# One transpose for both heads of a unit in attention blocks 0 to 7

### What is the reference?

```python
for i in range(lp // Q_BLOCK):                 # blocks of 128 queries
    ...
    z = jnp.einsum('bhqd,bhkd->bhqk', qb, kb).astype(jnp.float32) * scale
    ...
    log_keep = jnp.where(mask, jax.nn.log_sigmoid(-z), 0.0)
    log_stick = lax.cumsum(log_keep, axis=3, reverse=True) - log_keep
    w = jnp.where(mask, jnp.exp(jax.nn.log_sigmoid(z) + log_stick), 0.0)
    outs.append(jnp.einsum('bhqk,bhkd->bhqd', w.astype(v.dtype), vb))
```

### Which lines change?

In blocks 0 to 7 the weights of the second head are written right behind those of the first (each takes 128 (kb + 1) columns), and one transpose with twice the columns, issued behind the second head, turns both. It counts on the semaphore of the second head; TensorE waits for that one alone, and GpSimd, for either head, waits for it before it writes unit u + 2. In even units the second head's weights move from the tile FB to X by this. Blocks 8 to 16 stay as they were.

```diff
--- before.py
+++ after.py
@@ -109,6 +109,8 @@
 
 
 LAG = 3
+
+TWO_HEADS = 8
 
 SHARES = (0.0, 0.065, 0.2, 0.345, 0.965)
 
@@ -188,6 +190,9 @@
         spread(of(*SHARES[3:5]), late)
         return steps
 
+    def turned_with(self, u, hh):
+        return 1 if self.units[u][0] < TWO_HEADS else hh
+
     def slabs_by_unit(self):
         slabs = {self.unit_of['u', 16, None] - 2: [0], self.unit_of['mix', 4, 3] - 2: [1]}
         for k in range(2, 16):
@@ -298,8 +303,12 @@
             o = (u - len(PLANS[l].units)) % 3 * 2 * STICK_N
             return Xt[0:nq, o:o + 2 * STICK_N].rearrange("p (h c) -> p h c", h=2)
 
-        def weights(u, hh, nq):
-
+        def weights(l, u, hh, nq):
+
+            kb = PLANS[l].units[u][0]
+            if kb < TWO_HEADS:
+                o = W0 + (u + 1) % 2 * W_N
+                return Xt[0:nq, o:o + W_N // 2].bitcast(BF16)[:, 128 * (kb + 1) * hh:128 * (kb + 1) * (hh + 1)]
             if u % 2 == 0 and hh == 1:
                 return FB[0:nq, 2 * WT_N:2 * WT_N + W_N]
             o = W0 + ((u + 1) % 2 * 2 + hh) * (W_N // 2)
@@ -307,6 +316,9 @@
 
         def wt(u, hh, kbs, nq):
 
+            if kbs <= TWO_HEADS:
+                o = (u + 1) % 2 * WT_N + hh * kbs * nq
+                return FB[:, o:o + kbs * nq].rearrange("p (k t) -> p k t", t=nq)
             o = (u + 1) % 2 * WT_N + hh * (WT_N // 2)
             return FB[:, o:o + kbs * nq].rearrange("p (k t) -> p k t", t=nq)
 
@@ -512,7 +524,7 @@
                 kb, hp = PLANS[l].units[u]
                 nq = KB[kb][1] - KB[kb][0]
                 pe.wait_ge(act_done, ('v', l, kb))
-                for hh in range(2):
+                for hh in {PLANS[l].turned_with(u, hh) for hh in range(2)}:
                     pe.wait_ge(w_turned[u % 2][hh], (l, u, hh))
                 bank(4)
                 for n in range(kb + 1):
@@ -1269,8 +1281,9 @@
 
                         pool.wait_ge(dve_done, ('left', l, u, hh))
                         if u >= 2:
-                            pool.wait_ge(w_turned[u % 2][hh], (l, u - 2, hh))
-                        e.tensor_tensor(out=weights(u, hh, nq)[:, 0:n], in0=stick(l, u, nq)[:, hh, 0:n],
+                            with_ = plan.turned_with(u - 2, hh)
+                            pool.wait_ge(w_turned[u % 2][with_], (l, u - 2, with_))
+                        e.tensor_tensor(out=weights(l, u, hh, nq)[:, 0:n], in0=stick(l, u, nq)[:, hh, 0:n],
                                         in1=stick(l, u, nq)[:, hh, 1:n + 1],
                                         op=ALU.subtract).then_inc(*pool_done.event(('w', l, u, hh)))
                     for k in slabs.get(u, []):
@@ -1404,8 +1417,17 @@
                             for kind, a, b in PLANS[l].unit_fills(u, 1):
                                 if kind in ('gb', 'gm') and b < 4:
                                     keep_merged(l, a, b)
+                        if kb < TWO_HEADS and hh == 0:
+                            continue
                         sp.wait_ge(pool_done, ('w', l, u, hh))
-                        e.dma_start_transpose(out=wt(u, hh, kb + 1, nq), in_=weights(u, hh, nq)[:, 0:128 * (kb + 1)]
+                        if kb < TWO_HEADS:
+                            o, side = W0 + (u + 1) % 2 * W_N, (u + 1) % 2 * WT_N
+                            e.dma_start_transpose(
+                                out=FB[:, side:side + 2 * (kb + 1) * nq].rearrange("p (k t) -> p k t", t=nq),
+                                in_=Xt[0:nq, o:o + W_N // 2].bitcast(BF16)[:, 0:256 * (kb + 1)]
+                            ).then_inc(*w_turned[u % 2][1].event((l, u, 1), 16))
+                            continue
+                        e.dma_start_transpose(out=wt(u, hh, kb + 1, nq), in_=weights(l, u, hh, nq)[:, 0:128 * (kb + 1)]
                                               ).then_inc(*w_turned[u % 2][hh].event((l, u, hh), 16))
                         late = 2 * (u + 3 - len(units)) + hh
                         if late == 1:
```

### Where does the old version spend its time?

How to read it: one execution, slowest core, us unless ns; L and a number is a source line. 1 busy time by engine, 2 the same in 40 slices (tenths; PEclk the granted TensorE clock), 3 DMA queues, 4 the chain that set the end, 5 groups by cost and what they waited for, 6 DMA issues and landing times.

```text
span 2167.0 us, 34430 instructions; the slowest of 8 cores (2148.8 to 2167.0 us)
## 1 busy us (share of the span) xinstructions
PE 1954.7 (90%) x12360; PEld 891.6 (41%) x12360; DVE 1230.6 (57%) x1241; ACT 775.5 (36%) x1285; POOL 652.9 (30%) x415
## 2 busy tenths in 40 slices
PE   4689888899589999999998998999949999999997
PEld 1234443344244444444444444444424444444443
DVE  2357667898465433434462676999846644344355
ACT  3346654555122111111244566656513210111134
POOL 0156366677320000000001664887732000000000
PEclk9789999999799999999999999999979999999999
DMA  9745497898990835713126555977699033033013
GB/s 211 95 73 90 79 152 128 140 168 144 208 216 2 117 40 78 107 29 60 40 78 115 91 96 106 184 174 158 147 200 227 5 59 59 1 59 59 1 40 117
DMA packets 413940, 224.96 MB, mean 104 GB/s; under 512 B 328528, under 2 KB 381904, under 8 KB 413392
## 3 DMA queue, kind: packets, MB, share of 16 engines
q1 hardware_dynamic: 370368, 153.41, 32.9%
q0 software_dynamic: 43408, 69.36, 21.6%
HBM read 189.24 MB, written 35.68 MB: 104 GB/s over the span
## 4 chain that ended last, share of the span: by engine, by line
PE 80%; DMA 5%; issue 4%; SPq 4%; DVE 3%; ACT 3%; POOL 0%; DVEq 0%; ACTq 0%; POOLq 0%
PE psb L666 27%; PE psb L696 14%; PE psb L430 5%; PE psb L442 5%; PE psb L560 5%; PE psb L539 5%; PE psb L648 4%; SPq L1408 4%; PE psb L523 3%; PE psb L496 3%; PE psb L546 3%; PE psb L569 2%; DMA X<-xT 2%; PE psb L408 1%; DVE X L1077 1%
## 5 line engine op out<-in xcount | busy, mean ns | idle before, releaser
L1077 DVE TENSOR_TENSOR_SCAN X<-X,psb 128x656 f32<-128x656 f32 (+16 forms) x264 | 617.8, 2372 | 132.2 <-ACT X L867 131.7
L666 PE MATMUL psb<-H,MIX 128*128 128x512 bf16 x2816 | 617.9, 379 | 0.0
L1273 POOL TENSOR_TENSOR X<-X 128x272 bf16<-128x272 f32 (+16 forms) x198 | 389.5, 1970 | 235.7 <-DVE X L1077 170.3
L666 PEld LDWEIGHTS psb<-H,MIX 128*128 128x128 bf16 x2816 | 274.8, 98 | 330.2
L1125 DVE TENSOR_TENSOR MIX<-FB,psb 128x512 bf16<-128x512 f32 x176 | 120.7, 687 | 427.8 <-PE psb L666 426.7
L936 ACT ACTIVATE FB<-psb 128x512 f32<-128x512 f32 (+2 forms) x182 | 106.2, 584 | 706.5 <-PE psb L666 682.1
L696 PE MATMUL psb<-MIX 128*128 128x512 bf16 (+1 forms) x1584 | 318.7, 357 | 9.8 <-DVE MIX L1125 9.8
L867 ACT ACTIVATE X<-psb 128x800 f32<-128x800 f32 (+10 forms) x356 | 288.5, 834 | 68.5 <-PE psb L496 45.0
L1147 DVE TENSOR_TENSOR X<-X,psb 128x512 f32<-128x512 f32 (+1 forms) x390 | 260.3, 680 | 60.8 <-PE psb L696 59.0
L1293 POOL DMA_DIRECT2D MIX<-w_ffn_in x24 | 21.6, 907 | 674.1 <-PE psb L696 574.2
L696 PEld LDWEIGHTS psb<-MIX 128*128 128x128 bf16 x1584 | 142.7, 98 | 178.2 <-issue 13.9
(11 more groups left out here) (120 smaller groups left out, 1484.2 us busy)
## 6 DMA issues: line engine op xcount, KB each, us to landing
MIX<-w_ffn_in POOLq DMA_DIRECT2D x20, 1024.0 KB, 13.1
X<-xT SPq DMA_DIRECT2D x8, 2048.0 KB, 22.6
WB<-w_gates POOLq DMA_DIRECT2D x16, 768.0 KB, 8.5
WB<-w_gates_bf SPq DMA_DIRECT2D x16, 768.0 KB, 5.5
MIX<-w_ffn_out POOLq DMA_DIRECT2D x10, 1024.0 KB, 23.4
x_spill<-X SPq DMA_DIRECT2D x4, 2048.0 KB, 8.0
X<-x_spill SPq DMA_DIRECT2D x4, 2048.0 KB, 24.0
MIX<-merged SPq DMA_DIRECT2D x6, 1024.0 KB, 18.0
```

Source lines behind the costliest of these rows:

```text
L666: ins = e.matmul(PS(b[gu], 0, N), lhsT=MIX[:, o_:o_ + 128], rhs=H(kc, t0, t1), start=kc == 0, stop=kc == 7)
L1077: e.tensor_tensor_scan(out=left, data0=left, data1=PS(7, 0, 1, 0, nq).to_broadcast([nq, n]), initial=1.0, op0=ALU.mult, op1=ALU.add).then_ ...
L1273: e.tensor_tensor(out=weights(u, hh, nq)[:, 0:n], in0=stick(l, u, nq)[:, hh, 0:n], in1=stick(l, u, nq)[:, hh, 1:n + 1], op=ALU.subtract).t ...
```

### How fast was the old version?

| | before |
|---|---|
| median of 3 runs | 2164.74 us (2158.35 to 2166.44) |
| the profiled execution: time, span | 2168.89 us, 2167.0 us |
| spans of the 8 cores | 2148.8 to 2167.0 us |
| PE busy | 1954.7 us (90%) |
| DVE busy | 1230.6 us (57%) |
| ACT busy | 775.5 us (36%) |
| POOL busy | 652.9 us (30%) |
| chain that ended last | PE 80%, DMA 5%, issue 4%, SPq 4%, DVE 3%, ACT 3% |
| of it the transposes' issue, L1408 | 4% |
| DMA packets and bytes | 413940, 224.96 MB |

### Did it help?

Run time stayed within half a per cent, down by 0.48%.

The kernel after takes 2154.82 us (median of 20 runs) against 2164.73 us for the kernel before (20 runs). The ratio is 0.9952 with a 95% interval of 0.9939 to 0.9966, so the change saves about 10.4 us, or 0.48%. Runs in which the cores of a die had a lower clock, 4 of these 20, are left out of the ratio and of the times of the experiments; without them the kernel after took 2153.50 us.

The account below looks back on a forecast made before the run. The prediction took TensorE, busy for 90% of the span, to bound the kernel, with SyncE's queue limiting the short units at the beginning. Regaining 8 us of idle time gave 2164.7 - 8 = 2157 us, range 2144 to 2170 us.

Parts of the forecast that it names:

- the limit of the short units: First blocks of both layers: SyncE's queue, at 1.23 us per transpose issue, allows one unit in 2.46 us.
- The estimate for 4 to 8 squares: Blocks 1 to 3: issuing a joined transpose takes 1.3 to 1.5 us, saving about 1 us of queue time per unit.
- four stretches: Start of both layers' attention: TensorE idles 4.62, 4.61, 6.67 and 3.75 us, 19.7 us together, the most it can regain.
- the later blocks: Blocks after the first ones: TensorE is nearly full, so issues saved there are worth nothing.
- a bit under half: First blocks of both layers: 8 us of TensorE's 19.7 us idle time comes back; first landings and pipe filling stay.
- The feared loss: First blocks: joined landings of 5.3 us cost 0.65 us more per unit, giving 2180 us; slower by over 0.5%: chance 0.11.

### Why was the prediction right, and where it was off?

**What bounds the first blocks.** The prediction took SyncE's queue as the limit of the short units, at about 1.23 us an issue, and TensorE as the limit everywhere later. This was right, and it is the main cause of the result: the time saved is issue time of that queue in the first blocks of each layer. On one core, from 104 to 146 us, the queue issued 29 transposes before the change and was busy for 36.8 of the 42 us; after it, it issued 16 and was busy for 19.0 us. With the change complete except for a second issue per unit, the kernel took 2166.97 us (1.0021 of before), and with a spare transpose of a constant put into the queue for each unit, 2166.75 us (1.0029). Either takes all of the gain away.

**What a joined transpose costs the queue.** The estimate for 4 to 8 squares was 1.3 to 1.5 us; it measured 1.20 to 1.23 us in blocks 1 to 3, against 1.18 to 1.19 us for half the size. It grew behind them: 1.34 us against 1.20 us in block 4, and 2.01 us against 1.25 us for the 16 squares of block 7, where the queue had time. The Trainium skill, in DMA: Bandwidth & Descriptors, section Rules for kernel authors, says that many small transfers should be coalesced into a large one; the trace agrees, with 1.23 us of queue time in block 3 for two heads where 2 x 1.19 us were needed. The Trainium skill, on the same page, section Issuing engines are not separate DMA queues, calls the sequencer's time to start a DMA usually small beside the DMA itself. Here the measurement differs, and it decides: the issue took 1.19 us of a landing of 2.4 us, and it set the pace.

**Where the saved time can be taken back.** The prediction counted the idle time of TensorE in four stretches at the start of the two layers, 19.7 us, as the most that could come back, and gave the later blocks no value. With blocks 4 to 7 alone joined the kernel took 2164.91 us (1.0011 of before, no difference to be measured), and with blocks 0 to 3 alone 2151.31 us (0.9947), as fast as the whole change.

**The size.** The term that was mis-sized is the part of that idle time that comes back. The prediction put it at 8 us, a bit under half. From the first z to the first matmul with v of block 5, the median core went from 82.2 to 73.2 us in layer 0 and from 57.4 to 52.3 us in layer 1: 14.1 us. Of this, 3.3 us are a shorter wait for the first transposes of layer 0, and kernels without any gain had most of that too (18.4 and 18.5 us there, against 21.0 before and 17.7 after). So fewer issues give 11.3 us, up to about 12.1 us. Some of it is not idle time at all, and the sum had no term for it: TensorE's busy time over the same matmuls fell by 1.3 and 2.3 us in the two layers, with a granted clock over them of 0.79 instead of 0.78 and 0.93 instead of 0.90. A good half of the queue time saved did not come back: in block 1, whose four units went from 11.6 to 9.7 us in layer 0 and from 11.7 to 9.6 us in layer 1, a unit gained 0.5 us where the queue was relieved of 1.2 us, and in the chain that ended last on one core, from 104 to 146 us, the landing of transposes rose from 14.0% to 24.8%. The end time shows 10.4 us: 2157 us was forecast, 2154.82 us came, inside the range. That it came within 0.5% and not beyond was in part luck, as the interval of the saving reaches from 0.34% to 0.61%; and that it came so near to 8 us was too, since the guess of a bit under half was not worked out.

**Why the end shows less than the first blocks.** The metric is the slowest of 8 cores, and delays that hit single cores are of the gain's size. In the timed runs the slowest core of the kernel after lay 14 us above the median core, and that of the kernel before 11 us; the median core itself went from 2150.35 to 2137.03 us. The profiled run has such a case: the slowest core lost 12.8 us between blocks 13 and 14 of layer 0, where the seven others took 43.0 us each. Its queue, in order of time:

```profile
421.99 3.58 SPq L1430 DMA_TRANSPOSE FB<-FB  x1
425.67 0.51 SPq L1360 DMA_DIRECT2D merged<-CST  x1
426.33 25.10 SPq L1430 DMA_TRANSPOSE FB<-X  x3
451.53 0.52 SPq L1360 DMA_DIRECT2D merged<-X  x1
452.14 10.22 SPq L1430 DMA_TRANSPOSE FB<-FB  x1
```

Three issues took 25.1 us there, the last of them 18.06 us. The transpose issued before it, at 428.3 us, took 22.2 us to land, so data in flight were held up as well as the issue. A delay of that size, whose cause was not traced, also hit a core of the kernel with the spare transpose and one of that with blocks 0 to 3 alone (their slowest cores took 323.4 and 324.9 us from block 8 to 16, where the medians are 306.5 us in both), but no core of the kernel before, of that with two issues or of that with blocks 4 to 7 alone. So each of the three kernels in which blocks 0 to 3 are joined had one such core in its profiled run and none of the other three kernels had. One execution of each is too few to say whether the joining makes such delays more likely.

**A part of the profile that isn't the change.** In the profiled pair the median core is faster by 24.7 us (13.3 us in the timed runs), of which 7.8 us come from the stretch between block 16 and the FFN (112.9 to 108.0 us and 107.4 to 104.5 us). The kernel with two issues, which has no gain, took 109.2 and 104.6 us there, and that with the spare transpose 108.1 and 102.1 us. So the profiled run of before was a long one in that stretch, and the change did not shorten it. Those two kernels took about 5 us more than before in the end (ratios 1.0021 and 1.0029). Up to block 5 they lost 0.6 and 2.9 us, but without the wait for the first transposes of layer 0, which was a long one too in the profiled run of before, it is 3.1 and 5.6 us, most of the difference.

**The feared loss.** The prediction named a slower end of 2180 us, if GpSimd, which may write a buffer again only after the joined landing, had to wait for 5.3 us. The joined landing took 3.2 us against 2.4 us before, and GpSimd's waits for landings in 42 us grew only from 17.0 to 18.3 us. The condition did not come about in these blocks, though the landing is a larger part of what bounds them than before.

### What carries over to other kernels?

A queue that issues many small DMAs can be the limit of a stretch even though it counts as no busy engine: add up the issue durations over the stretch and divide by its length. Here the share was 36.8 of 42 us, and the chain that ended last confirmed it with 39.5% of issue time. Then fewer and larger DMAs pay, but only there; the same saving by itself where TensorE is full had no worth that could be measured. Expect only a part of the queue time back, as the landing bounds the stretch next. A spare issue that nobody waits for is a cheap test of such a limit. Where the metric is the slowest of several cores, compare the same milestone on each core as well, since a stall on one of them can hide or feign a gain of half a per cent.

### What did the runs show of the hardware that was not expected?

- The time to issue a transpose hardly grew from one head to two in blocks 1 to 3 (1.18 to 1.20 us, 1.19 to 1.23 us in block 3), and a transpose of one constant square took 1.11 us. From block 4 on doubling the squares cost more with each block: 1.20 to 1.34 us, 1.21 to 1.45 us, 1.22 to 1.54 us, and 1.25 to 2.01 us in block 7 (layer 0, medians of all cores).
- One issue on one core stalled for 18.06 us where the DMA share of the surrounding 260 us was 0.93, and it cost that core 12.8 us; the median issue there from 360 us on was 2.6 us.
- The first transposes of layer 0 landed late in all six kernels, on the slowest core up to 16.5 us after their issue before the change and up to 15.3 us with it, where 2.4 and 3.2 us are the medians soon afterwards on core 2. On core 2 of the kernel before, from 84 to 104 us, the queue named software_dynamic took 50.8% of the DMA engines' time and the one with the transposes 1.1%. Whether that holds them up was not tried; it is the longest idle stretch of TensorE that is left in the first blocks.
